# Three weight units of a decoder mixer split in two, digit sums on ScalarE, and reshaped softmax rounds

### Which function is being tuned?

```python
u = rmsnorm(h)
a = u @ w_in                       # 16 units of 128 columns, conv, pool, q, k, v, index q/k/w
y_c = silu(layernorm(depthwise_conv31(glu(a_conv)))) @ conv_pw
y_p = pool_mixer(a_pool)           # window means of 2, 4, 8, 16
sc = sum_h relu(qi_h . ki) * w_h   # index scores
sel = top_k(sc)                    # 64 of 256 for the prompt, 256 of 1025 for the samples
y_a = softmax(q . k over sel) @ v
y = concat([y_c, y_p, y_a]) @ w_out
```

### What was edited?

Units 9, 10 and 11 of each mixer become split units: ScalarE copies the high part, VectorE subtracts, TensorE runs three matmuls per block. For digits 0 to 4 VectorE only compares; ScalarE sums the 1025 flags and makes the verdict in two small steps. TensorE's sum of a digit's flags moves into the middle of the next unit, the taps run in four pieces of two rounds, and the top-8 rounds move: one each goes behind the counts 0, 1 and 2. In the softmax rounds the mask is applied with the sign turned, the scale is folded into the queries, and the probabilities are divided inside the transposing matmul by a scaled identity (`share`). The convolution's layer norm takes its variance as columns, inverts three columns and spreads them by matmuls. In the output part the pool product and a transpose go ahead of two parts of the output product.

```diff
-DIRECT = range(U_MIX + 9, U_MIX + 16)
+DIRECT = range(U_MIX + 12, U_MIX + 16)
...
+                split(L, u0 + 9)
                 act.wait_ge(sem["v_t"], at_layer(L, "v_t", 1))
                 act.activation(vn[:, :, :], PS[:, 6, 128:384].rearrange(
                     "p (a b) -> p a b", a=2), ACT.Copy).then_inc(sem["v_nat"], 1)
+
+                def summed(i):
+
+                    act.wait_ge(sem["beyond"], at_layer(L, "beyond", i + 1))
+                    act.activation(ties[:, :], ties[:, :], ACT.Copy, accum_out=rad[:, 6:7]).then_inc(sem["total"], 1)
+                    act.wait_ge(sem["total"], at_layer(L, "total", 2 * i + 1))
+                    act.activation(rad[:, 7:8], rad[:, 6:7], ACT.Relu, scale=-1.0, bias=rad[:, 3:4]) \
+                        .then_inc(sem["total"], 1)
+                    act.wait_ge(sem["total"], at_layer(L, "total", 2 * i + 2))
+                    act.activation(rad[:, 1:2], rad[:, 7:8], ACT.Relu, scale=-1.0, bias=con[:, C_ONE:C_ONE + 1]) \
+                        .then_inc(sem["count"], 1)
+
+                split(L, u0 + 10)
+                summed(0)
+                split(L, u0 + 11)
                 act.wait_ge(sem["conv_r"], at_layer(L, "conv_r", 1))
                 for c in range(2):
                     ins = act.activation(cacc[:, c, NP:], cacc[:, c, NP:], ACT.Identity,
                                          bias=pars[:, DWB + c:DWB + c + 1])
                 ins.then_inc(sem["conv_s"], 1)
-                for m in range(16, 19):
-                    split(L, u0 + m)
+                summed(1)
+                summed(2)
+                summed(3)
+                split(L, u0 + 16)
+                summed(4)
+                split(L, u0 + 17)
+                split(L, u0 + 18)
...
                         act.wait_ge(sem["c_var"], at_layer(L, "c_var", 1))
-                        act.activation(crs[:, :], PS[:, 6, 0:NT], ACT.Sqrt, scale=1.0 / 256,
-                                       bias=epsb[:, 0:1]).then_inc(sem["c_rms"], 1)
+                        act.activation(crt[:, 0:2], PS[:, 6, 0:2], ACT.Sqrt, scale=1.0 / 256, bias=epsb[:, 0:1])
+                        act.activation(crt[0:NB, 2:3], PS[0:NB, 6, 2:3], ACT.Sqrt, scale=1.0 / 256,
+                                       bias=epsb[0:NB, 0:1]).then_inc(sem["c_rms"], 1)
...
                     at_least = trial if i else radi[:, 0:1]
-                    linked(ts(ties[:, :], Z[:, :], at_least.bitcast(F32), 0.0, AL.is_ge, AL.add, accum_out=cnt))
-                    tt(reach, cnt, rank, AL.is_ge).then_inc(sem["count"], 1)
+                    if i < SUMMED:
+                        ts(ties[:, :], Z[:, :], at_least.bitcast(F32), None, AL.is_ge).then_inc(sem["beyond"], 1)
+                    else:
+                        linked(ts(ties[:, :], Z[:, :], at_least.bitcast(F32), 0.0, AL.is_ge, AL.add, accum_out=cnt))
+                        tt(reach, cnt, rank, AL.is_ge).then_inc(sem["count"], 1)
                     if i == len(SHIFTS) - 1:
...
                 turned(7, ak[:, :])
+                split(L, u0 + 9)
                 top8()
 
                 linked(tt(ctmp[:, :, :, :], stc[:, :, :, :],
                 dve.tensor_reduce(cacc[:, :, NP:], ctmp[:, :, :, :], AX.X, AL.add).then_inc(sem["conv_r"], 1)
                 plain(8, av[:, :])
                 counted_ = count_above_zero()
-                turned(9, aq[:, 0, :])
+                split(L, u0 + 10)
+                turned(9, aq[:, 0, :], SCALE)
                 rope_end(ak[:, :], 2)
                 signs(counted_)
                 p0 = count(0)
-                turned(10, aq[:, 1, :])
+                split(L, u0 + 11)
+                top8()
+                turned(10, aq[:, 1, :], SCALE)
                 rope_end(aq[:, 0, :], 2)
                 digit(0, p0)
                 p1 = count(1)
-                turned(11, aq[:, 2, :])
+                top8()
+                turned(11, aq[:, 2, :], SCALE)
                 rope_end(aq[:, 1, :], 2)
                 digit(1, p1)
                 p2 = count(2)
-                turned(12, aq[:, 3, :])
+                top8()
+                turned(12, aq[:, 3, :], SCALE)
                 rope_end(aq[:, 2, :], 2)
                 digit(2, p2)
                 p3 = count(3)
                 digit(5, p5)
                 p6 = count(6)
                 top8()
-                top8()
 
                 digit(6, p6)
                 p7 = count(7)
-                top8()
-                top8()
...
                     s = sp_[:, j % 2, :, :]
-                    linked(stt(s, bias[:, :].unsqueeze(1).to_broadcast([128, 2, 384]), -BIG, PS[:, 2:4, 0:384],
-                               AL.mult, AL.add))
-                    dve.tensor_reduce(spm[:, j % 2, 0:4:2], s[:, :, 0:256], AX.X, AL.max)
-                    k = step(L, dve.tensor_reduce(spm[:, j % 2, 1:4:2], s[:, :, 256:384], AX.X, AL.max))
-                    after(L, k)
-                    ts(spm[:, j % 2, :], spm[:, j % 2, :], -SCALE, None, AL.mult).then_inc(sem["s_masked"], 1)
+                    linked(stt(s, bias[:, :].unsqueeze(1).to_broadcast([128, 2, 384]), BIG, PS[:, 2:4, 0:384],
+                               AL.mult, AL.subtract))
+                    dve.tensor_reduce(spm[:, j % 2, 0:4:2], s[:, :, 0:256], AX.X, AL.min)
+                    dve.tensor_reduce(spm[:, j % 2, 1:4:2], s[:, :, 256:384], AX.X, AL.min) \
+                        .then_inc(sem["s_masked"], 1)
 
                 def norm(j):
                     dve.wait_ge(sem["p_exp"], at_layer(L, "p_exp", j + 1))
                     after(L, step(L, dve.reciprocal(sps[:, j % 2, :], sps[:, j % 2, :])))
-                    for b, (lo, hi) in enumerate(((0, 256), (256, 384))):
-                        t = sp_[:, j % 2, :, lo:hi]
-                        ins = tt(t, t, sps[:, j % 2, b:4:2].unsqueeze(2).to_broadcast([128, 2, hi - lo]), AL.mult)
-                    ins.then_inc(sem["p_norm"], 1)
+                    if j:
+
+                        dve.wait_ge(sem["p_t"], at_layer(L, "p_t", 2 * j))
+                    tt(share[:, :, :], ident.unsqueeze(1).to_broadcast([128, 4, 128]),
+                       sps[:, j % 2, :].unsqueeze(2).to_broadcast([128, 4, 128]), AL.mult).then_inc(sem["p_norm"], 1)
...
+                def inverted():
+
+                    dve.wait_ge(sem["c_rms"], at_layer(L, "c_rms", 1))
+                    dve.reciprocal(crt[:, 0:2], crt[:, 0:2])
+                    dve.reciprocal(crt[0:NB, 2:3], crt[0:NB, 2:3]).then_inc(sem["c_inv"], 1)
+
                 def normalized():
 
-                    dve.wait_ge(sem["c_rms"], at_layer(L, "c_rms", 1))
-                    linked(dve.reciprocal(crs[:, :], crs[:, :]))
+                    dve.wait_ge(sem["c_wide"], at_layer(L, "c_wide", 1))
                     for c in range(2):
-                        ins = tt(cacc[:, c, :], cacc[:, c, :], crs[:, :], AL.mult)
+                        ins = tt(cacc[:, c, :], cacc[:, c, :], PS[:, 6, 0:NT], AL.mult)
                     ins.then_inc(sem["c_norm"], 1)
...
-                def whole(m):
+                def whole(m, middle=None):
 
                     raw_ready(pe, L, u0 + m)
                     pe.wait_ge(sem["x_all"], at_layer(L, "x_all", KD))
                     pe.wait_ge(sem["chunk"], at_layer(L, "chunk", m - 1))
                     for k in range(KD):
+                        if k == KD // 2 and middle is not None:
+                            digit(middle)
                         ins = pe.matmul(PS[:, m % 2, 0:NT], raw[:, (u0 + m) % RAW, col(k)], x_all[:, k, :],
                                         start=(k == 0), stop=(k == KD - 1))
...
-                whole(9)
+                unit(9)
 
 
                 pe.wait_ge(sem["glu"], at_layer(L, "glu", 2))
                 for b in range(2):
                     ins = pe.transpose(PS[:, 6, 128 + 128 * b:256 + 128 * b], av[:, 128 * b:128 * b + 128], ident)
                 ins.then_inc(sem["v_t"], 1)
-                whole(10)
+                unit(10)
                 pe.wait_ge(sem["rope"], at_layer(L, "rope", 4))
                 turned(9)
                 pe.wait_ge(sem["v_nat"], at_layer(L, "v_nat", 1))
-                digit(0)
-                whole(11)
+                unit(11, lambda k: digit(0) if k == KD // 2 else None)
                 pe.wait_ge(sem["rope"], at_layer(L, "rope", 5))
                 turned(10)
-                digit(1)
-                whole(12)
+                whole(12, middle=1)
                 pe.wait_ge(sem["rope"], at_layer(L, "rope", 6))
                 turned(11)
-                digit(2)
-                whole(13)
+                whole(13, middle=2)
                 pe.wait_ge(sem["rope"], at_layer(L, "rope", 7))
                 turned(12)
-                digit(3)
-                whole(14)
+                whole(14, middle=3)
+                taps(0, 2)
                 digit(4)
-                taps(0, 2)
+                taps(2, 2)
                 digit(5)
```

(54 more changed lines are left out.)

### What did one profiled run look like?

How to read it: one execution, slowest core, us unless ns; L and a number is a source line. 1 busy time by engine, 2 the same in 40 slices (tenths; PEclk the granted TensorE clock), 3 DMA queues, 4 the chain that set the end, 5 groups by cost and what they waited for, 6 DMA issues and landing times.

```text
span 1136.4 us, 27658 instructions
## 1 busy us (share of the span) xinstructions
PE 1078.3 (95%) x9374; PEld 1024.2 (90%) x9374; DVE 740.0 (65%) x1211; ACT 513.5 (45%) x830; POOL 190.0 (17%) x241
## 2 busy tenths in 40 slices
PE   6999999999779999999999999999987899999996
PEld 5999999988459999999999999998873799999995
DVE  5667744688975766764476666448889466777544
ACT  5544443631454644443464444345216455444432
POOL 4211100411311311110042111004212022111001
PEclk9999999999899999999999999999998999999998
DMA  8464565443536455555435465563345445555541
GB/s 282 163 229 150 220 210 195 162 142 107 152 97 203 134 183 183 185 185 178 155 112 193 176 232 179 198 245 122 114 139 143 100 154 190 179 181 184 185 148 39
DMA packets 90464, 191.17 MB, mean 168 GB/s; under 512 B 12322, under 2 KB 48482, under 8 KB 90402
## 3 DMA queue, kind: packets, MB, share of 16 engines
q1 hardware_dynamic: 87426, 184.82, 48.7%
q0 software_dynamic: 2976, 5.53, 2.1%
HBM read 187.71 MB, written 2.59 MB: 167 GB/s over the span
## 4 chain that ended last, share of the span: by engine, by line
PE 85%; DVE 6%; ACT 4%; issue 2%; SPq 1%; DMA 1%; POOL 0%; DVEq 0%; POOLq 0%; ACTq 0%
PE PS L1111 24%; PE PS L1112 23%; PE PS L1113 23%; PE PS L1219 4%; PE PS L1147 2%; PE PS L1249 2%; DVE w_lo L601 1%; SPq L264 1%; PE PS L1158 1%; PE PS L1159 1%; PE PS L1162 1%; DVE rstd_post L630 1%; ACT w_hi L380 1%; PE PS L1225 1%; PE PS L1481 1%
## 5 line engine op out<-in xcount | busy, mean ns | idle before, releaser
L601 DVE TENSOR_TENSOR w_lo<-raw,w_hi 128x1024 fp32r<-128x1024 f32 x295 | 394.6, 1338 | 307.9 <-ACT w_hi L380 305.4
L380 ACT ACTIVATE w_hi<-raw 128x1024 fp32r<-128x1024 f32 x295 | 310.7, 1055 | 250.7 <-PE PS L1113 209.9
L1111 PE MATMUL PS<-x_hi,w_hi 128*128 128x264 f32 x1456 | 415.7, 286 | 0.7 <-DVE w_lo L601 0.6
L1112 PE MATMUL PS<-x_lo,w_hi 128*128 128x264 f32 x1456 | 412.6, 283 | 0.0
L1113 PE MATMUL PS<-x_hi,w_lo 128*128 128x264 f32 x1456 | 412.3, 283 | 0.0
L1111 PEld LDWEIGHTS PS<-x_hi,w_hi 128*128 128x128 f32 x1456 | 274.2, 188 | 2.3 <-DVE w_lo L601 1.6
L1112 PEld LDWEIGHTS PS<-x_lo,w_hi 128*128 128x128 f32 x1456 | 274.4, 188 | 0.1
L1113 PEld LDWEIGHTS PS<-x_hi,w_lo 128*128 128x128 f32 x1456 | 273.0, 188 | 0.0
L1111 PE MATMUL PS<-h_hi,w_hi 128*128 (+1 forms) x832 | 237.2, 285 | 3.7 <-DVE h_lo L1054 3.7
L1113 PE MATMUL PS<-h_hi,w_lo 128*128 (+1 forms) x832 | 236.9, 285 | 0.0
L1112 PE MATMUL PS<-h_lo,w_hi 128*128 (+1 forms) x832 | 236.2, 284 | 0.0
(11 more groups left out here) (255 smaller groups left out, 994.8 us busy)
## 6 DMA issues: line engine op xcount, KB each, us to landing
raw<-in_wts SPq DMA_DIRECT2D x312, 512.0 KB, 3.7
kv<-in_kT SPq DMA_DIRECT2D x128, 64.0 KB, 2.0
kx<-in_kxT SPq DMA_DIRECT2D x128, 32.0 KB, 2.1
vx<-in_vC POOLq DMA_DIRECT2D x48, 64.0 KB, 2.3
raw<-in_vC SPq DMA_DIRECT2D x32, 64.0 KB, 2.3
kv<-in_vC SPq DMA_DIRECT2D x32, 64.0 KB, 2.0
out_yT<-h SPq DMA_DIRECT2D x8, 132.0 KB, 1.8
vx<-in_vC SPq DMA_DIRECT2D x16, 64.0 KB, 1.8
```

The source lines that it names most:

```text
L380: act.activation(w_hi[:, u % SPLIT, :], raw[:, u % RAW, :], ACT.Copy) \
L601: tt(w_lo[:, u % SPLIT, :], raw[:, u % RAW, :], w_hi[:, u % SPLIT, :].bitcast(F32), AL.subtract) \
L1111: pe.matmul(out, w_hi[:, w, cols], hi, start=start, stop=False)
L1112: pe.matmul(out, w_hi[:, w, cols], lo, start=False, stop=False)
```

### How fast was the old version?

| what | value |
| --- | --- |
| measured time, median of 3 runs | 1144.7 us (1140.73 to 1146.01) |
| the profiled execution | 1138.1 us, span 1136.4 us |
| TensorE busy, instructions | 1078.3 us (95%), 9374 |
| VectorE busy | 740.0 us (65%) |
| ScalarE busy | 513.5 us (45%) |
| subtraction for a low part, line 601 | x295, mean 1338 ns |
| copy for a high part, line 380 | x295, mean 1055 ns |
| 250 to 265 us: TensorE, VectorE, ScalarE busy, clock | 14.86, 14.09, 1.84 us, 1.00 |
| 280 to 295 us: the same | 12.99, 13.63, 0.93 us, 0.89 |
| 310 to 325 us: the same | 9.71, 14.46, 10.75 us, 0.89 |

### Faster or slower?

New time over old: 1.0051, so slower.

| | before | changed |
| --- | --- | --- |
| median of 9 runs | 1144.7 us (1140.11 to 1147.42) | 1147.89 us (1146.41 to 1152.5) |
| ratio, 95% interval | | 1.0051 (1.0028 to 1.0074) |
| span of the profiled execution | 1136.4 us | 1145.6 us |
| TensorE, VectorE, ScalarE busy | 1078.3, 740.0, 513.5 us | 1086.1, 734.8, 536.0 us |

The ratio is worth 5.8 us (0.0051 x 1144.7). It is estimated from all executions and is not the quotient of the two medians, which lie 3.2 us apart (1.0028, the lower end of the interval). The two profiled executions lie further apart, 9.2 us, because the one of before is a fast sample of its kind: 1138.1 us where the median is 1144.7. So the traces are used to place the time, and the timed ratios to size it. Each ratio is uncertain by some 0.2%, which is 2.3 us, and a difference of two ratios by some 3.5 us.

A forecast was written before the change was run, and what follows sets the result against it. TensorE, busy 95% of the span, was taken as paced by others, such as VectorE, inside the mixer. Per layer 3.4 + 1.5 - 3.3 - 1.6 = 0.0 us, -3 to 0 over two layers: 1143 us, range 1133 to 1152.

The forecast's parts named there:

- Units: Mixer units 9, 10 and 11: splitting saves TensorE 2.1 us but adds waits; net plus 3.4 us per layer.
- The clock falls after the idle times: In the mixer, a lower clock after TensorE's idle times would add about 1.5 us per layer.
- The taps give back 2 to 3 us: In the convolution's taps, moving three top-8 search rounds out would give back 2 to 3 us per layer.
- ScalarE's order: Copies for units 10 and 11 come behind other ScalarE work; TensorE would stand idle 2 to 4 us twice.
- Softmax: In the softmax rounds VectorE is the limit, and its shorter work takes off 3.3 us per layer.
- Output part: The pool product goes ahead of 12 matmuls, mostly covering a 1.87 us wait: minus 1.6 us per layer.
- The strongest way to the other side: In the mixer, delayed units and lower clock cost 8 us per layer, not 5: 1151 us; over 0.5% slower: 0.24.

### Why was the prediction wrong?

The prediction was 1143 us, no change that counts, from a sum of 4.9 us per layer lost on the split units, 3.3 won in the softmax rounds and 1.6 won in the output part. Measured were 1147.89 us against 1144.7, ratio 1.0051 (1.0028 to 1.0074), some 5.8 us slower. The time lies inside the range of 1133 to 1152 us; the direction was missed (a slowdown of over 0.5% had a chance of 0.24), as the three terms cancelled on paper and do not on the chip. Two steps failed: the 2 to 3 us per layer that the taps of the convolution were to give back, which came to 0.55 to 0.71, and VectorE as the limit of the softmax rounds, where the DMA queue set the time.

**The main cause of the slowdown is the split of units 9, 10 and 11.** With these three plain again, and all the rest of the change in, the kernel took 1133.99 us, ratio to before 0.9945 (0.9925 to 0.9964). The split therefore costs about 12 us, 6 per layer, give or take 3.5 in all, and the rest of the change gains 6.3.

- *Units: a split unit saves TensorE 0.7 us, but waits for its copy and its subtraction; unit 11 would start near 270 us.* The mechanism was right and close in place: it started at 270.42, after idle times of 1.04, 2.77 and 1.95 us ahead of units 9, 10 and 11. From the last matmul of the index scores to the first of the taps the changed kernel took 34.88 and 34.90 us in the two layers, for 28.45 in both before: 6.4 us more. The prediction's 3.4 us with the 2 to 3 us of the taps added back make 5.4 to 6.4, so this part was sized well.
- *The clock falls after the idle times and costs 1.5 us.* In these units it fell in layer 0 alone: unit 10 took 4.6 us at a granted clock of 0.63, and 3.0 us in layer 1 at 1.00, after the same idle time. But unit 11 started 18.84 and 18.86 us after the last index matmul, as it waited for its subtraction in both. What was counted as a cost of its own ran inside a wait that was counted already.
- *The taps give back 2 to 3 us, because three rounds of the search for the largest 64 scores have left them.* This is the first step that failed. VectorE did get free, 10.61 us busy in 15.0 for 14.65 in 15.8, yet the taps' stretch shrank by 0.71 us in layer 0 and 0.55 in layer 1: TensorE's matmuls and its pauses fill it. VectorE had been nearly full there without being what TensorE waited for. Even this little need not come from the moved rounds: of two kernels with plain units and the new softmax rounds, the one with the moved rounds (and with digit sums on ScalarE) took 15.17 and 13.66 us in the taps and the one without took 15.65 and 13.13.
- *ScalarE's order holds up unit 10 behind the value copy and unit 11 behind the sum of digit 0.* Right. Moving those two copies ahead, and nothing else, took 7.5 us off (give or take 3.5), to 1140.41 us. The Trainium skill, "PSUM — Partial Sum Buffer", section "Engine vs sequencer instructions", calls ScalarE's queue strictly first in, first out; the trace agrees, with 4.30 us of idle time of ScalarE ahead of the sum and the copy at 267.93 behind it.
- *Softmax: VectorE is the limit, and loses 3.3 us per layer.* This is the second step that failed. VectorE was busy 14.46 of 15 us there, and each operation did shrink (1.02 to 0.69 us for the normalization, 1.79 to 0.16 for the reciprocal), but from the first product with the cached keys to the second it took 20.69 and 20.68 us before and 20.79 and 21.04 after. The floor is the DMA queue: 32 page loads issued one by one in 17.2 us after the first product has let go of the buffer, then 1.6 us until the second product starts. The wait for them was in the waits of before already, 1.8 and 2.0 us, and should have been read as "little more to win here". With half of the loads left out, the stretch fell to 18.79 and 20.02 us with the old rounds and to 17.32 and 19.58 with the new. The Trainium skill, "DMA: Bandwidth & Descriptors", section "Issuing engines are not separate DMA queues", calls the sequencer's time to start a DMA usually small beside the DMA itself. Here the measurement decides otherwise: one load of 64 KB took 0.54 us to issue and 2.1 us from issue to landing, and 32 issues in a row are the stretch.
- Even so, the new rounds and the new layer norm alone made the kernel before faster by 4.4 us (ratio 0.9961, 0.9941 to 0.9981), and by 0.4% too with half of the loads left out. The total is thus 2.2 us per layer and not 3.3, by a way that the sum did not have. Most of it goes with the clock: the mean granted clock was 0.9910 over those ten executions and 0.9865 over the thirty of the kernel before, where 0.001 more went with 0.77 us less, which makes some 3.5 us, an estimate. In the profiled executions the clock between the two key products was 0.84 and 0.85 before and 0.92 and 1.00 with the new rounds, and after the second product of layer 1 it was 0.82 and 1.00. What in the new rounds holds the clock up stays open, and so does why the taps of layer 1 were short (13.13 us for 15.30): the kernels with the new rounds and plain units all had 13.13 to 13.66 us there, those with the old rounds 15.30 to 16.07, while layer 0 shows no such difference (15.17 to 16.05 for 15.22 to 15.78).
- *Output part: 1.6 us per layer.* The wait went as said: from 1.87 to 0.21 us, and with it 1.66 us per layer in the changed kernel's trace. With this order alone the kernel took 1139.56 us against 1141.57 for the kernel before on the same chip (ratio 0.9982, 0.9962 to 1.0003), 2 us in both layers together; the timed runs cannot tell this from 3.2 us or from nothing.
- *The strongest way to the other side: the delay and the clock cost 8 us per layer and the time is 1151 us.* This was the side it came out on, with 6 us per layer in place of 8, and without the clock's part in it.

The parts add up, as far as the noise lets one say: +12 for the split, -4.4 for the softmax and layer norm, -2 for the output order make 5.6 us, and 5.8 were measured. That leaves nothing for the digit sums on ScalarE and the moved rounds of the top-8 search: taken with plain units, they neither cost nor gain more than some 3.5 us. They were not run by themselves.

### What carries over to other kernels?

A faster form of a product that needs two more steps on other engines is bought with their order, not only with their time: ask where in each engine's program the new step stands, and what it stands behind. A gain on an engine that is busy for 95% of a stretch counts only up to the next wait; look for a wait that is already there and short (here 1.8 us for the keys), because it is the floor that the gain will hit. A cost that falls inside a wait already counted should not be counted a second time. And when terms of unlike certainty cancel in a sum, the least certain gain should be discounted first.

### What did the runs show of the hardware?

- The same idle time of TensorE was followed by different clocks. In the changed kernel, after 2.77 us of idle time in layer 0, the first 16 matmuls of 264 columns started some 0.22 us apart, the rest 0.12; after 2.78 us in layer 1, and after 1.95 us in layer 0, they ran at 0.12 at once. The second key product took 1.92 us in some executions and 2.2 to 3.64 in others, and not always the longer wait was followed by the slower product (1.98 us by 3.64, 2.57 by 1.92, and no wait at all by 2.24).
- The mean granted clock of an execution goes with its time: over 30 executions of the kernel before it ran from 0.977 (1148.56 us) to 0.993 (1137.19 us), 0.77 us for each 0.001.
- The stretch of the 496 small matmuls of the taps took 13.1 to 16.1 us by the runs, though the first 128 take 2.76 us, a pace that would make 10.7. The pauses between them (0.14 to 2.35 us) are ended by nothing that the profile shows, and differ between layers and between kernels whose taps are the same.
- A load of 64 KB took the queue 0.54 us to issue: 16.8 to 17.9 us for 32 over all kernels, with old rounds and with new.
